# Two of three dilations accumulated in PSUM, and half of the W1 casts moved, in a decoder block on eight cores

### Which function is being tuned?

```python
DILATED_PATTERNS = ((128, 1), (512, 4), (2048, 16))
def reference(x, ...):                      # x (4, 8192, 1024) f32; 12 heads of 64; d_ff 4096
    hn = rms_norm(h, norm1_g)
    proj = hn @ w_in                        # q, k, v (768 wide each), u, z (256 each)
    attn = mixture_of_dilations(q, k, v, slopes)
    gmlp = chunked_spatial_gating(u, z, ...)
    mixed = concat([rms_norm(attn, attn_out_g), rms_norm(gmlp, gmlp_out_g)])
    h = h + mixed @ w_out
    hn = rms_norm(h, norm2_g)
    h = h + square(relu(hn @ w_ff1)) @ w_ff2
    return rms_norm(h, final_norm_g)

def dilated_window_attention(q, k, v, slopes, window, dilation):
    # query t sees keys t, t-d, ..., t-window (d = dilation), ALiBi penalty, softmax;
    # returns the output and the log of the softmax's denominator
def mixture_of_dilations(q, k, v, slopes):
    w = softmax(stack(lses)); return sum(w * stack(outs))
```

### What was edited?

Slots 0 to 15 of a step are reordered into four groups t of four slots: two units of dilation 1 and two of dilation 4 that cover the same 512 queries. Their products with the values accumulate in PSUM, bank 4 for one head and bank 5 for the other, over the four slots; VectorE then copies both banks into the accumulator (two copies of 128x512 per group, for four moves before), ahead of the bias product of that slot. Dilation 16 stays as it was, in slots 16 to 23. A dilation 4 unit now spans two residues of one block, so it has four tiles of 128 queries instead of one of 256 and two of 128. The values of a step are loaded in five parts instead of three. The fetch of the denominators, the store and the broadcast of their reciprocals move from GpSimd's DMA queue to SyncE's, with the inversion in slot 8 instead of 6 (4 in step 11). Tiles 0 to 3 of W1 are cast DRAM to DRAM on GpSimd's queue in steps 7 to 10 and loaded as bf16 in step 11; tiles 4 to 7 are cast through SBUF as before. On SyncE's queue, the residual rows for MLP tile 0 (`h<-x_res`) are now issued ahead of the store of step 9's attention output instead of behind it.

```diff
@@ -52,6 +52,7 @@
 FIRST_BLOCK = {1: 15, 4: 3, 16: 0}
+V_PARTS = [(0, 0, 8, 5), (0, 8, 17, 13), (1, 0, 2, 7), (1, 2, 5, 15), (2, 0, 2, 23)]
 KEY_BLOCKS = {1: 17, 4: 20, 16: 32}
...
@@ -412,7 +413,7 @@
...
     def rdn_slot(P):
-        return 4 if P == 11 else 6
+        return 8
     FOLD_AT = {(8 + i // 3, 4 + 8 * (i % 3)): i for i in range(8)}
...
@@ -462,11 +463,12 @@
...
         return old[-1] if old else None
-    W1_N = {n: 16 * len([m for m in range(0 if n < 8 else 8, n + 1) if w1_buf(m) == w1_buf(n)]) for n in range(64)}
+    W1_CAST = (4, 5, 6, 7)
+    W1_N = {n: 16 * len([m for m in range(n + 1) if w1_buf(m) == w1_buf(n) and (m in W1_CAST) == (n in W1_CAST)]) for n in range(64)}
     def w1_arrived(eng, n):
-        eng.wait_ge((W1c_in if n < 8 else W1_in)[w1_buf(n)], W1_N[n])
+        eng.wait_ge((W1c_in if n in W1_CAST else W1_in)[w1_buf(n)], W1_N[n])
     def f1_bank(f):
@@ -483,7 +485,7 @@
...
         if d == 4:
-            return [[(r, 4 + j) for j in range(4)] for r in range(4)]
+            return [[(r, 4 + t) for r in range(4)] for t in range(4)]
         return [[(4 * g + j, 1) for j in range(4)] for g in range(4)]
     def qk_tiles(d, u):
@@ -498,9 +500,23 @@
...
         if r1 == r:
-            return [(r, b, 128, 0, 2, True, False), (r, b - 1, 0, 0, 1, False, True), (r, b1, 384, 1, 1, False, True)]
+            return [(r, b, 128, 0, 2, True, False), (r, b - 1, 0, 0, 1, False, False), (r, b1, 384, 1, 1, False, False)]
         return [(r, b - 1, 0, 0, 1, True, False), (r, b, 128, 0, 1, False, True),
                 (r1, b1 - 1, 256, 1, 1, True, False), (r1, b1, 384, 1, 1, False, True)]
+    def slot_unit(k):
+        if k >= 16:
+            return 2, k - 16
+        t, w = divmod(k, 4)
+        return w // 2, 2 * t + w % 2
+    SLOT_OF = {slot_unit(k): k for k in range(24)}
+    ACC_P = 16
+    def acc_count(P, k, hh):
+        return P * ACC_P + (2 * (k // 4) + hh + 1 if k < 16 else 8 + k - 16 + 1)
     def queries(t, d, r, b, n):
@@ -511,7 +527,7 @@
...
     def unit_ix(P, pi, u):
-        return P * 24 + pi * 8 + u
+        return P * 24 + SLOT_OF[(pi, u)]
     units2 = [(h, g) for h in range(2) for g in range(8)]
@@ -544,18 +560,39 @@
...
             sp.dma_start(out=mixs[row_tile(j), :, 6:8, :], in_=gst[:]).then_inc(gst_out, 16)
-        def load_values(P, pi):
+        def load_values(P, part):
             s, p = divmod(P, 6)
+            pi, b0, b1, last_slot = V_PARTS[part]
             d = PATTERNS[pi]
             if P >= 1:
-                sp.wait_ge(pv_mm, 24 * (P - 1) + 8 * (pi + 1))
-            lo = s * 2048 + FIRST_BLOCK[d] * 128 * d
-            src = vs[p, lo:s * 2048 + 4096, :]
+                sp.wait_ge(pv_mm, 24 * (P - 1) + last_slot + 1)
+            lo = s * 2048 + (FIRST_BLOCK[d] + b0) * 128 * d
+            src = vs[p, lo:lo + (b1 - b0) * 128 * d, :]
             if d == 1:
-                sp.dma_start(out=vaug[pi][:], in_=src.rearrange("(b i) c -> i b c", i=128)).then_inc(va_in[pi], 16)
+                sp.dma_start(out=vaug[pi][:, b0:b1, :], in_=src.rearrange("(b i) c -> i b c", i=128)).then_inc(va_in[part], 16)
             else:
-                sp.dma_start(out=vaug[pi][:].rearrange("p (b r) c -> p b (r c)", r=d),
-                             in_=src.rearrange("(b i r) c -> i b (r c)", i=128, r=d)).then_inc(va_in[pi], 16)
+                sp.dma_start(out=vaug[pi][:, b0 * d:b1 * d, :].rearrange("p (b r) c -> p b (r c)", r=d),
+                             in_=src.rearrange("(b i r) c -> i b (r c)", i=128, r=d)).then_inc(va_in[part], 16)
+        def fetch_sums(Q):
+            sp.wait_ge(acc_done, (Q + 1) * ACC_P)
+            sp.dma_start(out=dn[0:64, :], in_=acc[Q % 2][64:65, 0, :].rearrange("o (x j) -> o x j", j=32)).then_inc(dn_in, 16)
+            sp.dma_start(out=dn[64:128, :], in_=acc[Q % 2][0:1, 1, :].rearrange("o (x j) -> o x j", j=32)).then_inc(dn_in, 16)
...
@@ -609,26 +646,27 @@
...
         load_values(0, 0)
+        load_values(0, 1)
         sp.wait_ge(kh_out[0], 64)
...
         sp.wait_ge(kv_mm, len(KV))
-        load_values(0, 1)
+        load_values(0, 2)
+        load_values(0, 3)
         store_gate(9)
...
         sp.wait_ge(gmn_done, 8)
-        load_values(0, 2)
+        load_values(0, 4)
         store_gate(10)
-        for P in range(12):
-            if P >= 1 and P + 1 < 12:
-                load_values(P, 2)
-            if P + 1 < 12:
-                load_halo_keys(P + 1)
-            if P == 11:
-                load_values(P, 2)
-                break
+        for P in range(11):
+            if P >= 1:
+                fetch_sums(P - 1)
+                load_values(P, 4)
+            load_halo_keys(P + 1)
+            if P >= 2:
+                store_att(P - 2)
             if P == 7:
...
@@ -636,18 +674,21 @@
...
             load_values(P + 1, 0)
+            load_values(P + 1, 2)
+            if P >= 1:
+                store_reciprocals(P - 1)
+                broadcast_reciprocals(P - 1)
             if P in (8, 9):
...
             load_values(P + 1, 1)
+            load_values(P + 1, 3)
             if P in (8, 9):
...
             store_keys(P + 1)
-            if P >= 1:
-                store_att(P - 1)
         def store_w1(g):
...
...
@@ -687,15 +728,24 @@
...
             load_x(0, blk)
+        fetch_sums(10)
+        load_values(11, 4)
+        store_att(9)
         sp.dma_start(out=g2bc[:], in_=g2_d).then_inc(g2_in, 16)
-        store_w1(0)
-        store_w1(1)
+        sp.wait_ge(pv_mm, 264)
+        issue_w1(0, 0)
+        store_reciprocals(10)
+        issue_w1(0, 1)
+        broadcast_reciprocals(10)
         store_att(10)
-        store_w1(2)
-        store_w1(3)
+        issue_w1(0, 2)
+        issue_w1(0, 3)
         sp.wait_ge(pv_mm, 288)
+        fetch_sums(11)
         for blk in range(4):
             load_x(1, blk)
+        store_reciprocals(11)
+        broadcast_reciprocals(11)
         for g in range(4, 8):
...
@@ -788,10 +820,12 @@
...
                             in0=acc[P % 2][nps, hh, ch * 512:(ch + 1) * 512], in1=rec[nps, ch * 512:(ch + 1) * 512], op=ALU.mult).then_inc(attn_done, 1)
+        def cast_w1(i):
+            gp.dma_start(out=w1s[i], in_=w_ff1[i]).then_inc(w1s_out[i], 16)
         def load_w1(g):
...
                 f1_wait(gp, 0, (g - 4) * 4 + 3)
-                gp.wait_ge(w1s_out[g - 4], 16)
             gp.dma_start(out=W1b[w1_buf(g)][:], in_=w_ff1[g]).then_inc(W1c_in[w1_buf(g)], 16)
         def cast_w2(i):
@@ -863,6 +889,9 @@
...
                     cast_w2(i)
+            if P in (7, 8, 9, 10):
+                gp.wait_ge(bias_done, P * 24 + 14)
+                cast_w1(P - 7)
             if P == 10:
...
...
@@ -886,16 +913,7 @@
...
                     load_w1(6 if f == 13 else 7)
-                if (T, f) == (0, 16):
-                    gp.wait_ge(w1s_out[0], 16)
-                    gp.wait_ge(w1s_out[1], 16)
                 square_relu(T, f)
-                if (T, f) == (0, NF + 1):
-                    fetch_sums(11)
-                if (T, f) == (0, NF + 4):
-                    store_reciprocals(11)
-                if (T, f) == (0, NF + 6):
-                    broadcast_reciprocals(11)
             if T + 2 < 8:
...
@@ -1318,7 +1355,7 @@
...
                 for P1, k1 in SLOTS[n + 2:n + 4]:
-                    exp(P1, k1 // 8, k1 % 8)
+                    exp(P1, *slot_unit(k1))
             items = slot_fill(P, k)
...
@@ -1471,32 +1508,26 @@
...
             v.tensor_tensor(out=pv4, in0=pv4, in1=wt[wb][:, :, pi, :].unsqueeze(2).broadcast_to([128, 2, 2, 256]), op=ALU.mult).then_inc(bias_done, 1)
-        def accumulate(P, pi, u):
-            d = PATTERNS[pi]
-            U = unit_ix(P, pi, u)
-            gi, half = divmod(u, 2)
+        def accumulate(P, k):
+            U = P * 24 + k
+            if k < 16 and k % 4 < 3:
+                return
             v.wait_ge(pv_mm, U + 1)
-            if pi == 0 and u == 0 and P > 1:
-                v.wait_ge(attn_done, P * 8 - 8)
-            if pi > 0 and u == 0:
-                v.wait_ge(acc_done, U)
-            q = 2 * half
-            if d == 1:
-                dst = acc[P % 2][:, :, (4 * gi + q) * 128:(4 * gi + q + 2) * 128]
-                src = ps[:, 4 + U % 2, :].rearrange("p (h n) -> p h n", h=2)
-            elif d == 4:
-                dst = acc[P % 2][:, :, q * 512:(q + 2) * 512].rearrange("p h (c r i) -> p h r c i", r=4, i=8)[:, :, gi, :, :]
-                src = ps[:, 4 + U % 2, :].rearrange("p (h c i) -> p h c i", h=2, i=8)
-            else:
-                dst = acc[P % 2][:].rearrange("p h (c r i) -> p r (h c) i", r=16, i=8)[:, 4 * gi + q:4 * gi + q + 2, :, :]
-                src = ps[:, 4 + U % 2, :].rearrange("p (q c i) -> p q c i", q=2, i=8)
-            if pi == 0:
-                v.tensor_copy(out=dst, in_=src).then_inc(acc_done, 1)
-            else:
-                v.tensor_tensor(out=dst, in0=dst, in1=src, op=ALU.add).then_inc(acc_done, 1)
+            if k < 16:
```

(106 more changed lines are left out.)

### What did one profiled run look like?

One profiled execution on the slowest core, in us unless ns is written; L12 is line 12 of the kernel. 1 busy time (PEld: TensorE's weight loads), 2 busy tenths in 40 slices (PEclk: granted clock), 3 DMA queues, 4 the chain that ended last, 5 costly groups with the idle time before them and its releaser, 6 DMA issues.

```text
span 1852.4 us, 33165 instructions; the slowest of 8 cores (1838.6 to 1852.4 us)
## 1 busy us (share of the span) xinstructions
PE 1707.6 (92%) x11460; PEld 890.3 (48%) x11460; DVE 840.5 (45%) x1122; ACT 773.7 (42%) x1361; POOL 600.8 (32%) x509
## 2 busy tenths in 40 slices
PE   3999999989899897477999999999999999999997
PEld 2555555655455554243444444444444444444443
DVE  3676653989789799562314024023041141230102
ACT  3766755867577686242213123123032131231311
POOL 2212222245434345153314224224133142341330
PEclk8999999999899899788999999999999999999999
DMA  9765647788989785848556444642653564435333
GB/s 233 185 191 166 176 119 185 184 187 197 214 191 226 191 229 169 217 103 210 177 185 237 153 164 162 227 165 86 239 186 122 182 227 165 168 145 206 133 128 114
DMA packets 146385, 330.70 MB, mean 179 GB/s; under 512 B 72672, under 2 KB 90528, under 8 KB 134064
## 3 DMA queue, kind: packets, MB, share of 16 engines
q1 hardware_dynamic: 135984, 283.54, 46.9%
q0 software_dynamic: 10240, 45.03, 13.8%
HBM read 306.16 MB, written 62.59 MB: 199 GB/s over the span
## 4 chain that ended last, share of the span: by engine, by line
PE 81%; DMA 8%; issue 4%; DVE 4%; POOL 1%; ACT 1%; SPq 0%; DVEq 0%; ACTq 0%; POOLq 0%
PE ps L1112 24%; PE ps L1036 23%; PE ps L955 7%; PE ps L997 6%; PE ps L1016 6%; PE ps L1079 5%; PE ps L930 3%; PE ps L1060 3%; PE ps L946 2%; DMA dn<-acc 2%; DMA vaug<-vs 2%; DMA xt<-x_own 1%; POOL att L788 1%; DMA h<-x_res 1%; DVE P L1472 1%
## 5 line engine op out<-in xcount | busy, mean ns | idle before, releaser
L1112 PE MATMUL ps<-W2b,aT 128*128 128x512 bf16 x2048 | 443.3, 379 | 0.0
L1036 PE MATMUL ps<-hn2T,W1b 128*128 128x512 bf16 x1984 | 441.7, 380 | 0.0
L812 POOL TENSOR_TENSOR aT<-rl 128x512 bf16<-128x512 f32 x256 | 274.7, 1083 | 482.0 <-ACT rl L1283 481.6
L1247 ACT ACTIVATE P<-ps 128x1024 bf16<-128x1024 f32 x288 | 279.6, 1023 | 154.5 <-PE ps L1060 154.2
L1112 PEld LDWEIGHTS ps<-W2b,aT 128*128 128x128 bf16 x2048 | 200.4, 98 | 241.6
L1036 PEld LDWEIGHTS ps<-hn2T,W1b 128*128 128x128 bf16 x1984 | 193.9, 98 | 232.8 <-issue 3.7
L1283 ACT ACTIVATE rl<-ps 128x512 f32<-128x512 f32 x256 | 151.7, 598 | 299.9 <-PE ps L1036 258.5
L1517 DVE TENSOR_TENSOR h<-h,ps 128x512 f32<-128x512 f32 x64 | 44.0, 688 | 508.9 <-PE ps L1112 508.9
L1472 DVE TENSOR_TENSOR P<-P,wt 128x1024 bf16<-128x1024 bf16 x288 | 242.4, 854 | 46.5 <-ACT P L1247 40.3
L997 PE MATMUL ps<-hnT,wqk 128*128 128x512 bf16 x768 | 217.7, 391 | 5.0 <-issue 5.0
L1079 PE MATMUL ps<-P,vaug 128*128 128x128 bf16 (+1 forms) x1920 | 180.9, 234 | 38.2 <-DVE acc L1499 21.4
(11 more groups left out here) (97 smaller groups left out, 1381.7 us busy)
## 6 DMA issues: line engine op xcount, KB each, us to landing
W2b<-w2s SPq DMA_DIRECT2D x128, 512.0 KB, 6.5
W1b<-w1s SPq DMA_DIRECT2D x56, 1024.0 KB, 8.8
vaug<-vs SPq DMA_DIRECT2D x12, 1536.0 KB, 10.6
xt<-x_own SPq DMA_DIRECT2D x32, 512.0 KB, 5.1
h<-x_res SPq DMA_DIRECT2D x32, 512.0 KB, 8.5
out<-ot SPq DMA_DIRECT2D x32, 512.0 KB, 5.4
vs<-vst SPq DMA_DIRECT2D x48, 288.0 KB, 2.8
rec<-recs POOLq DMA_DIRECT2D x24, 512.0 KB, 6.6
```

The lines of the kernel that those rows point to most:

```text
L812: gp.tensor_tensor(out=aT[:, f, :], in0=rl[n % 2][:], in1=rl[n % 2][:], op=ALU.mult).then_inc(aT_done, 1)
L1036: m = pe.matmul(ps[:, bk, :], lhsT=W1b[w1_buf(n)][:, c, cc * 128:(cc + 1) * 128], rhs=hn2T[T % 2][:, c, :], start=c == 0, stop=c == 7)
L1112: m = pe.matmul(ps[:, blk, :], lhsT=aT[:, f, blk * 128:(blk + 1) * 128], rhs=W2b[n % NW2][:, cc, :], start=g == 0 and cc == 0, stop=g == 7 ...
L1247: act.activation(out=P2[U % 4][:], in_=ps[:, sA:sA + 2, :], func=AF.Exp).then_inc(exp_done, 1)
```

### How fast was the old version?

| | |
|---|---|
| time, median of 3 (lowest to highest) | 1861.21 us (1859.11 to 1865.27) |
| the profiled execution's own time | 1853.47 us |
| its span on the slowest core | 1852.4 us |
| busy, share of the span: TensorE / VectorE / ScalarE / GpSimd | 92% / 45% / 42% / 32% |
| granted TensorE clock, core 0 | 0.972 |
| attention steps 0 to 11 (first and last PSUM move start) | 310.6 to 835.1 us |

### Faster or slower?

Change in run time: +1.3%.

The kernel became slower. The ratio of its time to that of the kernel before is 1.0131, 95% interval 1.0096 to 1.0166; the medians of four runs each are 1892.31 and 1863.24 us. (The ratios here compare undisturbed runs; a median is over all runs of its kernel, some of which were disturbed, and is not a base for a difference.) The profiled execution took 1896.17 us.

What follows compares the result with a forecast made beforehand. The prediction took VectorE to bound attention narrowly, with TensorE setting the pace in 16 slots after the change and DMA capping the gain. 1861 less 33 (attention) and 17 (passage to the MLP) gave 1811 us, range 1785 to 1842.

Steps and rivals of the forecast that it cites:

- the lighter VectorE: Attention, 16 slots of dilations 1 and 4: copies replace moves, 5.4 us less VectorE work per pair; some 3 us back, 33 us.
- the waits of TensorE on PSUM moves: Attention: of TensorE's idle time, 18.0 + 13.7 us in 360 us ended on a PSUM move.
- price of 37 us of VectorE per step: Attention: 24 units of a head pair, each a 0.86 us bias product and 0.68 us PSUM move, need 37 us.
- 0.5 us per step for narrow matmuls: Attention, dilation 4: units take four narrow matmuls for three, adding 0.5 us per pair.
- up to 1 us for waits before a PSUM bank is used again: Attention: waits on the copies before a bank is used again add up to 1 us per pair.
- the DMA engines, 0.83 busy, cap the gain: Attention: DMA, busy for 0.83 of the stretch, caps the 33 us expected back.
- way to a slower kernel: Attention: TensorE stands 1.1 us more at 60 bank turns, DMAs queueing; 66 us against 50 gained, 1877 us; slower 0.07.
- The passage to the MLP: Attention's end to MLP: x_res ahead of the store and four casts gone from the crowd return about 17 us.
- the DRAM casts beside attention are off the path: Attention: the W1 casts moved beside it were claimed to be off the path; no time charged.
- The sum 1861 - 33 - 17 = 1811 us: Whole kernel: from 1861 us, 33 us off in attention and 17 us in the passage to the MLP.

### Why was the prediction wrong?

The main cause: the change moved the three small DMAs of the denominators from GpSimd's DMA queue to SyncE's and put the store of the attention output at the head of the step in that same queue. Store, loads of values, reciprocals, broadcast and scaling then form a round in which each waits for the one before it, and in mid-attention it takes 41.6 us where most steps of the old kernel took 36.5 to 39.5 us. The late queue cost most in step 8, which took 69.2 us for 39.2 before, 30 of the 41.8 us that attention lost; steps 1 to 7 together lost 5.7. Ahead of step 8 the same queue also waits for the attention outputs to land and loads the mixed rows and parts of W_out before the values, and in step 8 further parts of W_out stand behind the broadcast; so TensorE stood 11.9 us for values, 5.0 us for a copy held by GpSimd's scaling and 12.9 us for scores that ScalarE held up while it waited for W_out (core 0).

Three kernels show it. In the changed kernel, moving only that store (and in step 7 the wait and loads that stand behind it) behind the broadcast brought the ratio from 1.0131 to 1.0000; putting only the denominators' DMAs back on GpSimd's queue brought it to 1.0027; and the old kernel given that queue order, with the inversion two slots later and nothing else of the change, took 1.0227 times its time, 40 us more in steps 0 to 10. The later inversion is no rival: the first two of these kernels have it too.

The forecast's sum had no term for this move of DMAs between queues. It put it at nothing without a reason, and the runs put it at 32 to 40 us in steps 0 to 10. Its other steps, one by one:

- Attention was forecast to gain 33 us (3 us in each of 11 steps) from the lighter VectorE. This step failed by itself, apart from the queue: with the accumulation in PSUM alone, steps 0 to 10 took 420.0 us for 424.8, and the kernel's ratio was 1.0013 (0.9984 to 1.0041). Over the 17 slots from the last add of a step to the first dilation 16 add of the next, the shortest on core 0 was 24.6 us before and 24.8 us with the accumulation, so VectorE did not set the pace there. TensorE did: ScalarE waited 96.7 us for its scores in 360 us before and 98.1 with the accumulation. Halving the old moves in steps 2 to 10, which takes 4.3 us per step off VectorE with no narrow matmul and no bank turn, gave 3.4 us in all. The forecast took the waits of TensorE on PSUM moves, 31.7 us in 360, for what the change would give back; they were still 34.4 us with the accumulation, since 25.1 of it hangs on the adds of dilation 16. Its price of 37 us of VectorE per step was also too high, as the records of neighbouring instructions overlap: the three groups add up to 364.7 us where VectorE was busy for 351.4, which is 34.6 us per 24 bias products, against 35.3 us of TensorE (358.5).
- The forecast charged 0.5 us per step for narrow matmuls and up to 1 us for waits before a PSUM bank is used again. These runs can't tell the two apart. Their sum is small: in steps 0 to 10 the accumulation alone was still 4.8 us ahead.
- That the DMA engines, 0.83 busy, cap the gain was not shown by any run: the changed kernel had them 0.79 busy in the same stretch, and with the denominators back on GpSimd's queue they were 0.88 busy while attention took 34.3 us less. The loss was in the order of one queue and not in how busy the engines are. The forecast's way to a slower kernel, 1.1 us at each of 60 turns of a bank with sums and values queueing, named the queueing and priced it at the wrong place: the copies did wait 27.3 us for GpSimd's scaling in one stretch of 360 us, up to 5.8 us at a time, but TensorE's longest two waits, 12.9 and 11.9 us in step 8, were not at a copy.
- The passage to the MLP was forecast to give 17 us: step 11 gave 9.3 and the stretch behind it 5.4, 14.7 in all. The size was about right, the reason half wrong. With the residual rows (x_res) loaded ahead of the attention store but W1 cast as before, step 11 took 86.6 us, no less than the 84.7 of before and the 86.8 of the accumulation alone: the wait for h fell from 32.5 to 12.0 us and that for hn rose from 12.2 to 22.0, as VectorE now waited 12.7 us for the gain vector, whose load landed late. With four of the casts gone from there as well, step 11 took 78.5 us.
- That the DRAM casts beside attention are off the path was wrong: taking them out, with the denominators on GpSimd's queue, shortened steps 0 to 10 by 8.7 us, nearly all of it in step 8 (46.9 to 38.3), about what they save in step 11 (8.1 us).
- The sum 1861 - 33 - 17 = 1811 us thus became, in stages, +41.8 for attention and -14.7 for the passage.

The Trainium skill, page "DMA: Bandwidth & Descriptors", section "Anatomy of one DMA — SWDGE (gpsimd) path", says that DMA engines do not wait on semaphores and that "any semaphore wait happens on the issuing sequencer before dispatch". The trace agrees: SyncE's queue stood 85.7 us at the store's wait for the scaling, and the values behind it were issued 0.5 us after the store. A reading of the new queue in program order, with each wait's release time taken from the old trace, could have shown the round ahead of time.

What stays open: why steps 1 to 7 are shorter with the denominators on SyncE's queue and the store behind (255.9 us) than with the accumulation alone (263.8); and how much of the loss is due to the long issues of the reciprocals (up to 18.7 us), which were not tried by themselves. They are not needed for it: in the old kernel with the new queue order they took 0.3 to 5.6 us except ahead of step 8, and attention still lost 40 us. In the changed kernel with the store behind, step 8 keeps 58.6 us, and what of it is due to the queue and what to the casts was not tried.

### What carries over to other kernels?

When a DMA moves to another queue, write down that queue in program order and ask of each wait what stands behind it: a store that waits for a result must not stand ahead of the DMAs that the next such result needs. Work taken off an engine pays only in the slots where that engine is the last to finish; a quick test is to shrink its instructions and see whether the stage gets shorter. A cast moved beside another stage is not free there: here, with the DMA engines 0.83 busy in attention, it cost 8.7 us and saved 8.1. And when a loss is spread over a loop, measure it step by step first: here one step of eleven held 30 of 41.8 us.

### What did the hardware show beyond this?

On SyncE's queue of the changed kernel, the issue instruction of the reciprocals' store (16 KB) took 0.9 to 18.7 us in steps 1 to 8 of core 0 (10.36, 13.89 and 18.73 among them), where it came at most 0.2 us behind the issue of two loads of values of 384 KB each; the queue's engine issued nothing else in that time. With the attention store behind the broadcast it stood behind the same loads, but mostly 2 to 4 us later, and took 0.33 us. On GpSimd's queue in the old kernel the issue of the same store took 0.56 to 0.60 us on every core all through attention.
